# Two chunks share each level of a triangular inverse, one as a lower and one as an upper triangle

## The chip, the cores and the metric

The kernel runs on one core of a Trainium2 chip. The metric is the device time of one execution in microseconds. Engines are named as in the profile: PE is TensorE (PEld its weight loads), DVE is VectorE, ACT is ScalarE, POOL is GpSimd, SP is SyncE, which issues the loads.

## The reference

One inference step of a two-layer decoder trunk, for a prompt of 512 tokens and 8 sample tokens (520 columns in all): an attention layer and a gated DeltaNet layer, each followed by a SwiGLU. The change touches only the DeltaNet layer, whose delta rule works by head and by chunk. The kernel takes chunks of 128 tokens, four a head:

```
lmat = jnp.where(strict, jnp.einsum('nbhid,nbhjd->nbhij', kb, kc) * decay, 0.0)
tinv = lax.linalg.triangular_solve(eye + lmat, jnp.broadcast_to(eye, lmat.shape),
                                   left_side=True, lower=True)
u = tinv @ vb
w = tinv @ (kb * jnp.exp(gc)[..., None])
```

So for each head and chunk the inverse of a unit lower triangular 128 x 128 matrix is wanted; `kb` is k times beta, `decay` the exponential of the difference of two cumulated gates.

## The kernel before

Dense products (`product`, L702) multiply 128 x 1024 weight blocks into 520 columns as three products of high and low parts; a block is loaded by SP, converted on ACT (`w_hi`, L1292) and on DVE (`w_lo`, L1635). The DeltaNet layer runs as a software pipeline of ten turns, `turn(it, ...)`, which each engine runs through in an order written out by hand: a turn projects head `it` (stage g), prepares head `it - 1` (stage a: gates, norms, the inverse) and scans head `it - 2` over its four chunks (stage b, with the samples). Turn 0 has stage g alone, turn 1 no stage b, turns 2 to 7 all three (a loop of two turns each, with two jumps back), turn 8 no stage g, turn 9 stage b alone. The projections of a turn are 18 sixths of products (`product_sixth`, L969: eight matmuls of 260 columns), put at the `places` of a turn between the other matmuls; in turn 8 it is 30 sixths of the output gate.

The inverse is made by doubling: from blocks of size s on the diagonal to blocks of 2s, in seven levels, of which the first (`diag`, `one`) needs no product. All four chunks go through a level together, one matmul each. In level n, `level_p` multiplies T with the level's masked part of the matrix (`lev`, masked on POOL), on half of the columns (`by_half`, L1089); `one_plus_p` on DVE adds it to the identity (`ip`, L1986); `level_t` multiplies again for the next T, which ACT copies out (`to_t`, L1467), while PE turns the old T (`turned`, L1081) and DVE copies that as `tinvT` (L1999).

Around them, in PE's order of a turn: `gc` and `beta` (gates spread over the partitions), chunk steps `chunk_k`, `chunk_v`, `chunk_o` of stage b, `kk` (k times k, L1076), the levels, `dx` (the samples' products, L1195), `osum`, `outer`, `turn_k`, `turn_v`, `qk`. `osum` waits for `dv_lo` on DVE (the bank is read by `d_rows`, `dk_lo` and `dv_lo`, L2125 to L2128), `turn_k` for `s_new`. DVE also does the short convolution (`conv`, three taps, L1971), the chunk states (`new_state`, L2009) and `residue`. Instructions of an engine start in order, each wait holding back all that stands behind it.

## Time and profile before

| | us |
|---|---|
| median of 3 runs | 1604.59 |
| lowest and highest run | 1598.88, 1609.58 |
| the profiled execution | 1604.28 |
| its span, first to last instruction | 1602.5 |
| TensorE busy | 1507.8 (94%) |
| VectorE busy | 855.0 (53%) |
| ScalarE busy | 513.6 (32%) |
| GpSimd busy | 227.4 (14%) |

The spans of matmuls overlap, so a busy TensorE isn't one at its peak; a row of a timeline gives the start, the length to the end of the last instruction, and the idle time before with what ended it. The DeltaNet turns lie between about 700 and 1165 us.

### The profile page before, as it was taken

How to read it: one execution, taken by the hardware profiler on the slowest of the kernel's cores; microseconds unless marked ns; L12 is line 12 of the kernel's file. 1: busy time of each engine (PE TensorE's matmuls, PEld its weight loads, DVE VectorE, ACT ScalarE, POOL GpSimd, SP SyncE). 2: the span in 40 equal slices, each digit the busy share in tenths (PEclk: the TensorE clock that was granted, in tenths of full speed). 3: DMA queues.
4: the chain of work that ended last, by engine and by line, in shares of the span. 5: the costliest groups of instructions: out<-in, count | busy, mean ns of one | idle time of the engine just before them, and what ended most of it. 6: DMA issues, size and time to landing. Idle time of an engine off the chain costs nothing.

```text
span 1602.5 us, 30466 instructions
## 1 busy us (share of the span) xinstructions
PE 1507.8 (94%) x11924; PEld 1451.5 (91%) x11924; DVE 855.0 (53%) x1293; ACT 513.6 (32%) x784; POOL 227.4 (14%) x191
## 2 busy tenths in 40 slices
PE   6999999999999999968998989999999999999997
PEld 5987779999999999968987888889899999999997
DVE  5574434444344344577776776785554443443443
ACT  4222223322122122443434433443333222221233
POOL 5600002200000000212331233322020000000001
PEclk8998969999999999989999998999899999999999
DMA  6551123653464322311122211212133333333322
GB/s 183 149 144 38 50 64 95 213 175 114 134 201 138 99 84 79 92 33 48 40 59 55 69 45 41 69 54 70 49 110 92 92 92 92 92 92 92 91 76 83
DMA packets 241382, 147.71 MB, mean 92 GB/s; under 512 B 5884, under 2 KB 238865, under 8 KB 240868
## 3 DMA queue, kind: packets, MB, share of 16 engines
q1 hardware_dynamic: 239376, 140.61, 29.9%
q0 software_dynamic: 1584, 5.62, 1.1%
q8 instruction: 60, 0.98, 0.3%
q14 instruction: 30, 0.25, 0.0%
q10 hardware_dynamic: 332, 0.24, 0.0%
HBM read 137.28 MB, written 26.36 MB: 102 GB/s over the span
## 4 chain that ended last, share of the span: by engine, by line
PE 83%; DVE 10%; issue 4%; ACT 2%; DMA 1%; DVEq 0%; ACTq 0%; SPq 0%
PE acc L702 55%; PE acc L969 7%; PE aux L1089 6%; PE aux L1081 2%; PE aux L854 1%; DVE w_lo L1635 1%; DVE y L1971 1%; PE aux L1071 1%; PE acc L834 1%; PE aux L882 1%; ACT w_hi L1292 1%; PE aux L1195 1%; DVE ip L1986 1%; DVE h_lo L1642 1%; PE acc L918 1%
## 5 line engine op out<-in xcount | busy, mean ns | idle before, releaser
L1635 DVE TENSOR_TENSOR w_lo<-w_raw,w_hi 128x1024 fp32r<-128x1024 f32 x200 | 264.1, 1321 | 129.8 <-ACT w_hi L1292 123.9
L1292 ACT ACTIVATE w_hi<-w_raw 128x1024 fp32r<-128x1024 f32 x200 | 209.8, 1049 | 221.4 <-PE acc L702 183.5
L702 PE MATMUL acc<-h_hi,w_hi 128*128 128x260 f32 x1600 | 211.4, 284 | 4.7 <-ACT h_hi L1304 3.9
L702 PE MATMUL acc<-h_lo,w_hi 128*128 128x260 f32 x1600 | 210.3, 284 | 0.7 <-DVE h_lo L1642 0.7
L702 PE MATMUL acc<-h_hi,w_lo 128*128 128x260 f32 x1600 | 208.1, 283 | 0.0
L702 PEld LDWEIGHTS acc<-h_hi,w_hi 128*128 128x128 f32 x1600 | 199.5, 189 | 6.5 <-ACT h_hi L1304 4.9
L702 PEld LDWEIGHTS acc<-h_lo,w_hi 128*128 128x128 f32 x1600 | 200.1, 190 | 1.5 <-DVE h_lo L1642 1.5
L702 PEld LDWEIGHTS acc<-h_hi,w_lo 128*128 128x128 f32 x1600 | 198.9, 189 | 0.0
L2232 POOL TENSOR_TENSOR ssum<-ssum,sq 128x520 f32<-128x520 f32 x40 | 56.4, 1411 | 851.0 <-issue 734.8
L702 PE MATMUL acc<-g_hi,w_hi 128*128 128x260 f32 x928 | 124.9, 286 | 9.5 <-ACT g_hi L1331 5.1
L702 PEld LDWEIGHTS acc<-g_hi,w_hi 128*128 128x128 f32 x928 | 117.1, 191 | 12.0 <-ACT g_hi L1331 6.3
L702 PE MATMUL acc<-g_lo,w_hi 128*128 128x260 f32 x928 | 122.1, 283 | 0.0
L702 PE MATMUL acc<-g_hi,w_lo 128*128 128x260 f32 x928 | 121.1, 282 | 0.0
L1647 DVE TENSOR_TENSOR xT<-acc,xT 128x520 f32 (+1 forms) x64 | 44.7, 698 | 134.5 <-PE acc L702 133.3
L702 PEld LDWEIGHTS acc<-g_lo,w_hi 128*128 128x128 f32 x928 | 116.4, 190 | 0.0
L702 PEld LDWEIGHTS acc<-g_hi,w_lo 128*128 128x128 f32 x928 | 115.3, 188 | 0.0
L1331 ACT ACTIVATE g_hi<-gu 128x520 f32 (+1 forms) x44 | 28.1, 639 | 218.0 <-DVE gu L1667 218.0
L969 PE MATMUL acc<-h_hi,w_hi 128*128 128x260 f32 x512 | 80.8, 305 | 11.0 <-issue 6.6
L2322 POOL TENSOR_TENSOR lev<-lowT,delta 128x512 f32<-128x512 f32 x48 | 72.1, 1516 | 89.5 <-PE aux L1089 71.2
L969 PEld LDWEIGHTS acc<-h_hi,w_hi 128*128 128x128 f32 x512 | 70.0, 202 | 12.3 <-issue 7.6
L1971 DVE SCALAR_TENSOR_TENSOR y<-zc,wconv,y 128x512 f32<-128x512 f32 x72 | 77.1, 1071 | 4.9 <-DVE y L1971 2.0
L1652 DVE TENSOR_TENSOR up_n<-acc,rstd 128x520 f32<-128x520 f32 x44 | 30.8, 700 | 91.2 <-PE acc L702 91.2
(337 smaller groups left out, 2035.6 us busy)
## 6 DMA issues: line engine op xcount, KB each, us to landing
w_raw<-in_w_ffn_gate SPq DMA_DIRECT2D x44, 512.0 KB, 3.8
w_raw<-in_w_ffn_up SPq DMA_DIRECT2D x44, 512.0 KB, 3.8
w_raw<-in_w_ffn_down SPq DMA_DIRECT2D x32, 512.0 KB, 4.2
w_raw<-in_w_in_c SPq DMA_DIRECT2D x32, 512.0 KB, 4.1
w_raw<-in_w_in_a SPq DMA_DIRECT2D x16, 512.0 KB, 5.0
w_raw<-in_w_ffn_down SPq DMA_DIRECT2D x16, 384.0 KB, 3.5
w_raw<-in_w_out_a SPq DMA_DIRECT2D x8, 512.0 KB, 4.1
s_in<-in_state_gdn SPq DMA_DIRECT2D x8, 512.0 KB, 4.2
```

Of the source, the lines that this page charges most:

```text
L702: last = nc.tensor.matmul(acc[:, 2 * slot + b, 0:TH], w[:, slot, k * P:(k + 1) * P], x[:, k, b * TH:(b + 1) * TH], start=part == 0 and k == 0,
L969: last = nc.tensor.matmul(acc[:, 2 * slot + b, 0:TH], w[:, slot, k * P:(k + 1) * P], x[:, k, b * TH:(b + 1) * TH], start=j == 0 and k == 0 ...
L1081: tr = nc.tensor.transpose(aux[:, bank, c * P:(c + 1) * P], src(c), ident)
L1089: mm = nc.tensor.matmul(aux[:, bank, c * P // 2:(c + 1) * P // 2].rearrange("p (k s) -> p k s", s=1 << n), lhs(c), half_cols(x[:, c:c + 1] ...
L1292: nc.scalar.activation(w_hi[:, slot], w_raw[:, slot], ACT.Copy).then_inc(w_hi_made, 1)
L1331: nc.scalar.activation(g_hi[:, i], gu[:], ACT.Copy).then_inc(g_hi_made, 1)
L1635: nc.vector.tensor_tensor(w_lo[:, slot], w_raw[:, slot], w_hi[:, slot].bitcast(F32), ALU.subtract).then_inc(w_lo_made, 1)
L1647: nc.vector.tensor_tensor(halves(xT[:, m]), accv(slot), halves(xT[:, m]), ALU.add).then_inc(acc_read, 1)
L1652: nc.vector.tensor_tensor(halves(out), accv(slot), halves(rstd), ALU.mult).then_inc(acc_read, 1)
L1971: stage.done(f"tap_{name}{i}", nc.vector.scalar_tensor_tensor(y[:, r, 0:SEQ], zc[:, zslot, i:i + SEQ], column(wconv[:, i], r * GH + h), y[ ...
L2232: nc.gpsimd.tensor_tensor(ssum[:], ssum[:], sq[:, s], ALU.add).then_inc(ss_added, 1)
L2322: A.done(f"lev{n}", nc.gpsimd.tensor_tensor(lev[:, n % 2], lowT[:], mask, ALU.mult))
```

## The change

Chunks 0 and 2 (even) are kept transposed, as upper triangles, chunks 1 and 3 (odd) as lower ones. An even and an odd chunk then share one 128 x 128 matrix, `cmat`, in whose strict lower and strict upper triangles their entries stand, and the masks of a level take both. A level has three products of two pairs in place of three of four chunks: p (on `gmat`, the columns that `gather` adds up from both), u (a transpose of `jmat`, which ACT puts together), and t, whose result DVE adds to `t_odd` and `w_even` with row masks. ACT copies p and u out as `pmat` and `hmat`. `ip`, `bdecay`, `lowT`, `tinv` and `tinvT` go, and with them the fill of `ip` on POOL.

Besides, `betab`, `vb`, `kdec` and the decays (now per chunk, with the gate as the bias) are made on ACT; `kb` is made ahead of `kk`; the convolution's taps are put between the levels one by one; `kbg`, `rows_out` of k and `turn_k` move; a last transpose `t_turned` and its copy `t_odd` come at the end of a turn, and `gc` of the next turn waits for it; `osum`, the sixths and the levels 4 to 6 stand in another order.

The core of the diff:

```diff
-            places = [0, *range(2, 16), 18, 19, 22]
+            places = [0, *range(2, 13), 14, 15, 16, 18, 19, 22]
...
+                def pairs(name, bank, at, n, op):
+
+                    for g in range(QB // 2):
+                        last = op(aux[:, bank, at + g * n:at + (g + 1) * n], g)
+                    A.done(name, last)
...
-                    wait(ga["act"], "tinv" if n == 1 else f"t{n - 1}", ha)
+                    wait(ga["dve"], f"g{n}", ha)
                     wait(ga["pool"], f"lev{n}", ha)
-                    by_half(f"p{n}", 0, n, lambda c: lev[:, n % 2, c], tinv)
-                    if n > 1:
-                        turned(f"u{n - 1}", 1, lambda c: tinv[:, c])
+                    pairs(f"p{n}", 0, 0, P // 2, lambda out, g: nc.tensor.matmul(out, lev[:, n % 2, g], gmat[:, g * P // 2:(g + 1) * P // 2], start=True, stop=True))
+                    wait(ga["act"], f"j{n}", ha)
+                    pairs(f"u{n}", 1, 0, P, lambda out, g: nc.tensor.transpose(out, jmat[:, g], ident))
...
-                    wait(ga["dve"], f"ip{n}", ha)
-                    if n > 1:
-                        wait(ga["dve"], f"u{n - 1}", ha)
-                    if n < NL - 1:
-                        by_half(f"t{n}", 1, n, lambda c: tinvT[:, c], ip[:, n - 1])
-                    else:
-                        by_half(f"u{n}", 0, n, lambda c: ip[:, n - 1, c], tinvT, True)
+                    wait(ga["act"], f"h{n}", ha)
+                    pairs(f"t{n}", 0, P, P // 2, lambda out, g: nc.tensor.matmul(out, hmat[:, g], pmat[:, g * P // 2:(g + 1) * P // 2], start=True, stop=True))
...
-                    wait(ga["dve"], "kn", ha)
-                    by_chunk("kk", 0, cols(kn), cols(kn))
+                    wait(ga["dve"], "kb", ha)
+                    by_chunk("kk", 0, lambda c: cols(kn if c % 2 else kb)(c), lambda c: cols(kb if c % 2 else kn)(c))
...
-                    wait(ga["dve"], "one", ha)
-                    turned("t_turned", 1, lambda c: tinvT[:, c])
+                    wait(ga["pool"], "lev0", ha)
+                    pairs("u0", 1, 0, P, lambda out, g: nc.tensor.transpose(out, lev[:, 0, g], ident))
                 chunk_k(3)
                 weights_product(10)
...
+                level_p(4)
                 weights_product(16)
-                level_p(4)
+                weights_product(17)
+                level_t(4)
+                weights_product(18)
+                level_p(5)
+                weights_product(19)
+                level_t(5)
...
                     B.done("outer", mm)
-                weights_product(17)
-                level_t(4)
-                weights_product(18)
-                level_p(5)
-                weights_product(19)
-                level_t(5)
+                weights_product(20)
+                level_p(6)
...
                         wait(gb["dve"], "s_new", hb)
-                    turned("turn_k", 3, cols(kn))
...
-                if a_on:
                     wait(ga["act"], "silu_v", ha)
                     turned("turn_v", 2, cols(y[:, 2]))
                 weights_product(21)
...
                 weights_product(22)
                 if a_on:
                     by_chunk("qk", 1, cols(kn), cols(qn))
+                    turned("turn_k", 3, cols(kn))
                 weights_product(23)
+                if a_on:
+                    wait(ga["dve"], "w6", ha)
+                    pairs("t_turned", 0, 2 * P, P, lambda out, g: nc.tensor.transpose(out, t_odd[:, g], ident))
...
+                def level(n):
                     if a_on:
-                        wait(ga["pe"], "t_turned" if n == 0 else f"t{n}", ha)
-                        if n == 0:
-                            A.done("tinv", nc.scalar.activation(tinv[:].rearrange("p c m -> p (c m)"), aux[:, 1], ACT.Copy))
-                        else:
-                            A.done(f"t{n}", nc.scalar.activation(half_cols(tinv, n), packed(1, n), ACT.Copy))
+                        wait(ga["dve"], f"w{n - 1}", ha)
+                        A.done(f"j{n}", nc.scalar.activation(jmat[:].rearrange("p g (k two s) -> p (g k) two s", two=2, s=1 << n), kept(n), ACT.Copy))
+                        wait(ga["pe"], f"p{n}", ha)
+                        A.done(f"pm{n}", nc.scalar.activation(pmat[:], aux[:, 0, 0:P], ACT.Copy))
+                        wait(ga["pe"], f"u{n}", ha)
+                        A.done(f"h{n}", nc.scalar.activation(hmat[:].rearrange("p g m -> p (g m)"), aux[:, 1, 0:2 * P], ACT.Copy))
+
+                def decays(c):
+                    A.done(f"dc{c}", nc.scalar.activation(decay[:, c], decay[:, c], ACT.Exp, bias=ncol[:, c, bass.ds(ha, 1)]))
...
+                    wait(ga["pe"], "beta", ha)
+                    A.done("betab", nc.scalar.activation(halves(betab), auxv(0), ACT.Copy))
...
+                    for c in (1, 3):
+                        decays(c)
+                    wait(ga["pool"], "mask_u", ha)
+                    for c in (0, 2):
+                        A.done(f"du{c}", nc.scalar.activation(decay_u[:, c // 2], decay_u[:, c // 2], ACT.Exp, scale=-1.0,
+                                                              bias=tokcols[:, c, bass.ds(64 + ha, 1)]))
...
-                to_t(3)
+                if a_on:
+                    decays(0)
+                    decays(2)
+                level(4)
...
+                level(5)
...
+                level(6)
...
                     silu(G, "k", it, y[:, 1])
...
                 if a_on:
-                    wait(ga["dve"], "kbg", ha)
+                    wait(ga["pe"], "turn_v", ha)
+                    for c in range(QB):
+                        A.done(f"vb{c}", nc.scalar.activation(vb[:, c], aux[:, 2, c * P:(c + 1) * P], ACT.Copy, scale=tokcols[:, c, bass.ds(ha, 1)]))
+                    wait(ga["pe"], "turn_k", ha)
+                    for c in range(QB):
+                        A.done(f"kd{c}", nc.scalar.activation(kdec[:, c], aux[:, 3, c * P:(c + 1) * P], ACT.Copy, scale=edk[:, c:c + 1]))
+                    wait(ga["pe"], "t_turned", ha)
+                    A.done("t_odd", nc.scalar.activation(odd_even(t_all)[:, 1], blocks(aux[:, 0, 2 * P:]), ACT.Copy))
...
+                def gather(n):
+                    wait(A, f"w{n - 1}", ha)
+                    A.done(f"g{n}", nc.vector.tensor_tensor(gmat[:].rearrange("p (k s) -> p k s", s=1 << n), half_cols(t_odd, n), half_cols(w_even, n, True), ALU.add))
+
+                def level(n):
+                    if not a_on:
+                        return
+                    if n == NL - 1:
+                        A.done("t_first", nc.vector.tensor_copy(half_cols(odd_even(t_all)[:, 0], n), half_cols(w_even, n)))
+                    wait(ga["pe"], f"t{n}", ha)
+                    new = aux[:, 0, P:2 * P].rearrange("p (k s) -> p k s", s=1 << n)
+                    A.done(f"t{n}", nc.vector.scalar_tensor_tensor(half_cols(t_odd, n), new, row_mask(n, 0), half_cols(t_odd, n), ALU.mult, ALU.add))
+                    out = half_cols(odd_even(t_all)[:, 0] if n == NL - 1 else w_even, n, True)
+                    A.done(f"w{n}", nc.vector.scalar_tensor_tensor(out, new, row_mask(n, 1), half_cols(w_even, n, True), ALU.mult, ALU.add))
+                    if n < NL - 1:
+                        gather(n + 1)
...
+                    wait(ga["act"], "betab", ha)
+                    wait(A, "kn", ha)
+                    A.done("kb", nc.vector.tensor_tensor(kb[:], kn[:], betab[:], ALU.mult))
...
                     wait(ga["pe"], "kk", ha)
-                    wait(ga["pool"], "lev0", ha)
-                    A.done("diag", nc.vector.tensor_tensor(tinvT[:], blocks(aux[:, 0]), lev[:, 0], ALU.mult))
-                    A.done("low", nc.vector.tensor_tensor(lowT[:], blocks(aux[:, 0]), bdecay[:], ALU.mult))
-                    wait(A, "diag", ha)
-                    A.done("one", nc.vector.tensor_tensor(tinvT[:], tinvT[:], identity, ALU.add))
+                    wait(ga["act"], "du2", ha)
+                    kk = odd_even(blocks(aux[:, 0]))
+                    A.done("c_odd", nc.vector.scalar_tensor_tensor(cmat[:], kk[:, 1], -1.0, odd_even(decay)[:, 1], ALU.mult, ALU.mult))
+                    A.done("c_even", nc.vector.scalar_tensor_tensor(ceven[:], kk[:, 0], -1.0, decay_u[:], ALU.mult, ALU.mult))
+                    wait(A, "c_even", ha)
+                    A.done("cmat", nc.vector.tensor_tensor(cmat[:], cmat[:], ceven[:], ALU.add))
                 new_state(2)
                 if g_on or tail:
...
+                if a_on:
+                    wait(ga["pe"], "u0", ha)
+                    new = blocks(aux[:, 1, 0:2 * P])
+                    A.done("t0", nc.vector.scalar_tensor_tensor(t_odd, new, row_mask(0, 0), identity, ALU.mult, ALU.add))
+                    A.done("w0", nc.vector.scalar_tensor_tensor(w_even, new, row_mask(0, 1), identity, ALU.mult, ALU.add))
+                    gather(1)
...
+                if a_on:
+                    A.done("kbg", nc.vector.tensor_tensor(kbg[:], kb[:], egb[:], ALU.mult))
                 if g_on:
-                    conv(G, "q", 0, it, 0)
-                to_tT(1)
-                one_plus_p(2)
+                    conv(G, "q", 0, it, 0, range(0, 1))
+                level(1)
                 if g_on:
                     scaled(zc[:, 1, CONV - 1:], n0 + 1, 1 - par)
+                    conv(G, "q", 0, it, 0, range(1, 2))
                 if tail:
                     gate_raw_on(1)
+                level(2)
...
+                if g_on:
+                    conv(G, "q", 0, it, 0, range(2, 3))
                 if a_on:
                     A.done("qg", nc.vector.tensor_tensor(qg[:], qn[:], egb[:], ALU.mult))
-                    A.done("kb", nc.vector.tensor_tensor(kbg[:], kn[:], betab[:], ALU.mult))
-                    wait(A, "kb", ha)
-                    A.done("kbg", nc.vector.tensor_tensor(kbg[:], kbg[:], egb[:], ALU.mult))
-                to_tT(2)
-                one_plus_p(3)
+                if g_on:
+                    rows_out(G, "k", 1, it, 1 - par)
+                level(3)
                 if b_on:
...
-                    rows_out(G, "k", 1, it, 1 - par)
+                    conv(G, "k", 1, it, 1, range(0, 1))
+                level(4)
...
                 if g_on:
-                    conv(G, "k", 1, it, 1)
+                    conv(G, "k", 1, it, 1, range(1, 2))
...
-                to_tT(4)
-                one_plus_p(5)
+                level(5)
...
+                if g_on:
+                    conv(G, "k", 1, it, 1, range(2, 3))
+                level(6)
...
-            R.done("ip_ones", nc.gpsimd.tensor_copy(ip[:].rearrange("p n c m -> p (n c) m"), ident.unsqueeze(1).to_broadcast([P, (NL - 1) * QB, P])))
...
+                        mask = delta[:, G_LEVEL + n * P:G_LEVEL + (n + 1) * P].unsqueeze(1).to_broadcast([P, QB // 2, P])
+                        A.done(f"lev{n}", nc.gpsimd.tensor_tensor(lev[:, n % 2], cmat[:], mask, ALU.mult))
...
+                    wait(ga["dve"], "cmat", ha)
+                    level(0)
                     level(1)
-                    wait(ga["dve"], "one", ha)
+                    wait(ga["pe"], "u0", ha)
```

## Rows read from the trace of the kernel before

**Rows 1.** The page, part 4: the chain that ended last, by line.

```profile
PE acc L702 55%; PE acc L969 7%; PE aux L1089 6%; PE aux L1081 2%; PE aux L854 1%; DVE w_lo L1635 1%; DVE y L1971 1%; PE aux L1071 1%; PE acc L834 1%; PE aux L882 1%; ACT w_hi L1292 1%; PE aux L1195 1%; DVE ip L1986 1%; DVE h_lo L1642 1%; PE acc L918 1%
```

**Rows 2.** Windows: length, busy PE, PEld, DVE, ACT, POOL, PEclk, DMA share, GB/s.

```profile
755.00:804.97 49.97, 47.12 (x369) 44.53 (x367) 38.22 (x70) 20.91 (x38) 14.98 (x10) 0.97 0.19 50
...
909.26:957.50 48.24, 45.63 (x368) 42.99 (x366) 38.12 (x70) 20.92 (x38) 14.96 (x10) 1.00 0.22 61
```

**Rows 3.** TensorE's waits, 755 to 1062: us in total, times, longest.

```profile
PE aux L1089 <- DVE ip L1986: 10.2, 18, 0.8
...
PE acc L969 <- issue: 6.6, 2, 3.4
...
PE aux L1081 <- DVE tinvT L2079: 4.6, 6, 0.8
```

**Rows 4.** TensorE's timeline, 923 to 935: start, length, instructions, idle before.

```profile
923.97 1.20 PE L969 MATMUL acc<-h_lo,w_hi 128*128 128x260 f32 x8
...
925.93 0.66 PE L1081 MATMUL aux<-const,tinvT 128*128 128x128 f32 x4 [0.77 <-DVE tinvT L2079]
...
932.22 1.00 PE L1089 MATMUL aux<-tinv,lev 128*128 128x64 f32 x8
...
933.05 0.60 PE L1081 MATMUL aux<-const,tinv 128*128 128x128 f32 x4
...
933.50 1.84 PE L1195 MATMUL aux<-kq,s_in 128*128 128x2 f32 x16
```

**Rows 5.** Timeline of VectorE and (last row) GpSimd, 910 to 942.

```profile
910.15 1.22 DVE L1635 TENSOR_TENSOR w_lo<-w_raw,w_hi 128x1024 fp32r<-128x1024 f32 x1
...
926.05 2.05 DVE L1635 TENSOR_TENSOR w_lo<-w_raw,w_hi 128x1024 fp32r<-128x1024 f32 x1
...
931.54 0.35 DVE L2009 SCALAR_TENSOR_TENSOR state<-state,sm,aux 128x128 f32<-128x128 f32 x1 [2.28 <-PE aux L1132]
...
931.80 0.74 DVE L1971 SCALAR_TENSOR_TENSOR y<-zc,wconv,y 128x512 f32<-128x512 f32 x1
...
932.71 0.75 DVE L1971 SCALAR_TENSOR_TENSOR y<-zc,wconv,y 128x512 f32<-128x512 f32 x1 [0.16 <-DVE y L1971]
...
940.91 0.41 DVE L2125 CAST kv_rows<-aux 72x256 fp32r<-72x256 f32 x1
...
941.67 0.29 DVE L2128 TENSOR_TENSOR kv_rows<-aux,kv_rows 8x128 fp32r<-8x128 f32 x1
...
933.30 1.29 POOL L2322 TENSOR_TENSOR lev<-lowT,delta 128x512 f32<-128x512 f32 x1 [2.82 <-PE aux L1089]
```

**Rows 6.** ScalarE's timeline, 911 to 957.

```profile
911.81 0.28 ACT L1474 ACTIVATE vnew<-aux 128x128 f32<-128x128 f32 x1
...
911.97 0.65 ACT L1496 ACTIVATE sqg<-y 128x520 f32<-128x520 f32 x1
...
912.50 0.74 ACT L1479 ACTIVATE y<-zc,wconv 128x520 f32<-128x520 f32 x1
...
953.18 1.28 ACT L1487 ACT_TABLE_LOAD   x1
...
956.75 1.06 ACT L1292 ACTIVATE w_hi<-w_raw 128x1024 fp32r<-128x1024 f32 x1 [2.28 <-PE acc L969]
```

**Rows 7.** Timelines of GpSimd, VectorE and TensorE at the stage's start.

```profile
698.22 2.74 POOL L2309 COPY ip<-const 128x3072 f32<-128x3072 f32 x1
...
698.60 3.44 DVE L1635 TENSOR_TENSOR w_lo<-w_raw,w_hi 128x1024 fp32r<-128x1024 f32 x1
...
702.29 3.83 PE L969 MATMUL acc<-h_hi,w_hi 128*128 128x260 f32 x16 [3.09 <-DVE z_rows L1979]
```

**Rows 8.** TensorE's timeline at 778 to 782, and the window behind it.

```profile
778.23 1.00 PE L1089 MATMUL aux<-tinv,lev 128*128 128x64 f32 x8
...
781.48 1.21 PE L969 MATMUL acc<-h_hi,w_hi 128*128 128x260 f32 x8
...
780.00:785.00 5.00, 5.00 (x36) 4.91 (x36) 4.76 (x11) 1.31 (x3) 2.51 (x2) 0.77 0.37 97
```

More of the change, by code:

```diff
@@ L488, in build @@
         ga = {e: Steps(sem(f"heads_a_{e}"), n) for e, n in {
-            "pe": ["gc", "beta", "ss_q", "tail_v", "ss_k", "kk", "t_turned", "p1", "t1", "p2", "u1", "t2", "p3", "u2", "t3",
-                   "p4", "u3", "t4", "p5", "u4", "t5", "turn_k", "p6", "u5", "turn_v", "u6", "qk"],
-            "act": ["gcb", "egb", "sq_q", "tap_v", "sq_k", "ln_q", "rs_q", "ln_k", "rs_k", "decay", "edk", "tinv",
[4 rows of a table removed]
-            "pool": ["rowsel", "mask"] + [f"lev{n}" for n in range(NL)],
+            "pe": ["gc", "beta", "ss_q", "tail_v", "ss_k", "kk", "u0"] + [f"{x}{n}" for n in range(1, NL - 1) for x in "put"] + [
+                "p6", "u6", "turn_v", "t6", "qk", "turn_k", "t_turned"],
+            "act": ["gcb", "egb", "sq_q", "betab", "tap_v", "sq_k", "ln_q", "rs_q", "ln_k", "rs_k", "dc1", "dc3", "du0", "du2", "edk",
[4 rows of a table added]
+                    "t_first", "t6", "w6", "dkq", "dvb", "keep_k", "keep_e", "keep_c", "attT"],
+            "pool": ["rowsel", "mask", "mask_u"] + [f"lev{n}" for n in range(NL)],
         }.items()}
@@ L1140, in turn @@
                         wait(ga["dve"], "attT", hb)
+                        wait(ga["act"], "t_odd", hb)
                     spread("gc", half_r[:, P:2 * P], rowsel)
@@ L1970, in conv @@
                     for i in taps:
+                        if i and i == taps[0]:
+                            wait(stage, f"tap_{name}{i - 1}", h)
                         stage.done(f"tap_{name}{i}", nc.vector.scalar_tensor_tensor(
@@ L2030, in turn @@
                 new_state(0)
-                if a_on:
-                    wait(ga["pe"], "beta", ha)
-                    A.done("betab", nc.vector.tensor_copy(halves(betab), auxv(0)))
                 residue(1)
@@ L2185, in _ @@
             turn(0, 0, True, False, False)
[L2186 removed]
+            own(ppool, "kv_zero")
             turn(1, 1, True, True, False)
```

133 lines of the change are left out of this document (48 added, 85 removed), and 8 rows, old and new, of the table ga.

## Prediction

> **What bounds the kernel now.** I read the chain of the work that ended last first: TensorE's matmuls are nearly all of it, the dense products (L702) with 55% first, and of the DeltaNet heads' turns L969, L1089 and L1081 with 15% [rows 1]. So what counts is how long TensorE takes for a turn. Then the windows: a full turn, the one from 909.26, lasts 48.24 us, with TensorE busy 45.6, VectorE 38.1, ScalarE 20.9 and GpSimd 15.0 [rows 2]; TensorE is the bound, VectorE a busy second. Then TensorE's waits: over six full turns 10.2 us for `ip` and 4.6 for `tinvT`, 2.5 a turn; the 6.6 marked "issue" at the weight products come at the loop's two jumps back [rows 3]. Last the timeline of one turn: the inverse's matmuls stand between sixths of the weight products, which cover their round trips, at about 1.05 us each [rows 4]. From start to start the waits are longer than the page has them: the sixth at 923.97 ends its issue at 925.02, the transpose starts at 925.93, that is 0.91 and not 0.77, as the page counts from the end of the last matmul's tail. Added up like that over the turn, TensorE waits some 4.5 of 48.2 us, and works 43.7.
>
> **The change, part by part.** *TensorE's work.* Four calls on a half cost 0.83 us (932.22 to 933.05), four transposes 0.45 (933.05 to 933.50) [rows 4]. A head now has 12 groups of four half calls, 10.0, and six groups of transposes, 2.8: 12.8 us. After: 12 groups of two, 5.0, and eight of two transposes, 1.8: 6.8. Removed: 6.0 us a head, all on the path. A turn without waits is then 37.7 us. So 8 heads could give 48 us, and the waits now there 27 more. What decides is the new waits.
>
> *A level's round trip.* Now p goes out, VectorE makes `ip`, t follows, ScalarE copies T, the next p; VectorE's second copy (`u`) has until the next t. After the change the next p needs t, then t, w and g on VectorE one after the other. The nearest row for a 128-column VectorE step is `state`, 0.35 us long, its follower 0.26 behind it [rows 5]; an instruction that waits for the one before on its own engine starts 0.16 after it (the taps). So 0.26 + 0.35 + 0.16 + 0.28 for g, and some 0.35 for t's tail on TensorE and the two hand-overs: 1.4 us from the end of t's issue to p. One sixth covers 1.05: **0.35 stays open, at p3 and p5**, and p3 has 0.05 more, since GpSimd's `s_decayed` (L2344) runs beside its gather. From p to t there are j, p, pm, u, h: some 1.4 us from p's start, with ScalarE steps from 0.28 at 128 columns [rows 6] to an estimate of 0.4 at 256; p, u and a sixth fill 1.7, so t doesn't wait.
>
> *What VectorE is made to do between.* VectorE works in order, so what stands ahead of a level's t delays it.
> - p2: `new_state(3)` waits for the third chunk's product; behind it come `kbg` (0.61), a tap (0.74 and 0.16), then t1, w1, g2. 0.26 + 0.61 + 0.90 + 1.05 + 0.2 = 3.0 us after that product, of which one sixth less the product's tail, 0.85, is covered: **2.1**.
> - osum: the matmul before p4 waits for `dv_lo`, and `d_rows` to `dv_lo` take 1.05 (940.91 to 941.96) [rows 5]. They now stand behind t3, w3 and g4, and t3 is the matmul right ahead of osum; today they were done by then. 1.0 for the tail and three steps, 1.05, hand-over 0.2: **2.3**, and p4 hides in it.
> - p1: t0, w0, g1 stand behind `new_state(2)`, a conversion and `residue(3)`. The conversion takes 1.22 alone and 2.05 beside GpSimd's masks [rows 5]; GpSimd has half as much to do, but lev0 to lev2 still fall into it. Open time 0.8 to 1.6; I take **1.5**, since three masks still follow one another there.
> - kk: needs `kb`, which needs `kn`, so 0.9 more on VectorE, less 0.25 of slack: **0.65**. `lev0`, now behind kk, then meets a sixth and costs nothing; without that sixth it would cost 1.0.
> - p6: only `outer` (0.5) lies between t5 and it: **0.9**. Then turn_v waits for `s_new`, as long as a conversion, behind g6: **0.4**.
>
> The long VectorE row at 926.05 is nearly a case of the Trainium skill's rule (SBUF — State Buffer, Who interferes with whom) that a VectorE instruction with two SBUF inputs and a GpSimd one that reads SBUF exclude each other for a whole instruction. By it the conversion would wait for one half-size mask, an estimate of 0.65 us from half of the 1.29 that a mask takes today [rows 5], p1 would be open for 1.4 and the sum 0.6 us lower.
>
> Inside a turn that is 8.6 us of new waits; 37.7 + 8.6 = 46.3, against 48.2: **-1.9**, and I keep -1.8 for small gaps. Six full turns: -10.8.
>
> *The seam between turns.* ScalarE gets `betab`, `vb` and `kdec`, and j, pm, h in place of one copy a level. A 128-column step follows 0.16 after the one before (911.81 to 911.97), and a scale per partition makes a step 0.09 longer (0.74 against 0.65) [rows 6]: 0.26 each. At the turn's end `kdec` waits for turn_k, now almost the last matmul group: 4 x 0.26, `t_odd` 0.3, `kq` 0.2, the table load 1.28, a conversion 1.0, gcb 0.5, egb 0.6, hand-over 0.1: 5.0 us until `beta` may start. TensorE has for it, after turn_k's tail, the transposes, two sixths, gc and v0: 2.4. **2.6 stays open**, split between gc (which now waits for `t_odd`) and beta. Today ScalarE has 2.28 us of slack there (the conversion at 956.75, which waited for TensorE) [rows 6]. Queued behind beta on TensorE: the whole first half of the turn. Bounds: 2.2 with no charge for the scale, 3.1 with each step at its full 0.28 and the tail unhidden. It counts at the starts of turns 2, 3, 5, 7 and 8; at 4 and 6 the jump back hides it [rows 3]: +13.
>
> *Turn 1* (no second head): 6.0 of work and 5.6 of waits go (counted like those above), and 7.2 come (kk 0.9, u0 0.55, p1 0.8, p2 0.45, t2 0.75, p3 and p5 0.35 each, p4 and p6 1.4 each as nothing stands ahead of them, t6 0.3): -4.4. *Turn 8* has 30 sixths for cover: -6.0 - 1.8 + 6.5 (kk 0.65, p1 1.3, p2 1.3, osum 2.3, turn_v 0.9): -1.3. *Start:* the constant fill of `ip` on GpSimd (2.74 us) goes; the conversion beside it took 3.44 instead of 1.22, and TensorE waited 3.09 for what stands behind it [rows 7]. `rowsel` stays beside it: -1.7.
>
> *The clock.* From 780 to 785 the granted clock was 0.77 of full, so at the lower level (1.2 GHz) for part of it, right after a stretch without a sixth, from 778.2 to 781.48, filled by half calls, transposes and `dx` alone [rows 8]. That turn took 49.97 us, the one from 909.26 48.24 [rows 2]: 1.8 us for one fall, in one turn of six (those behind the jumps back apart). Now the stretch from the sixth ahead of p2 to the one behind t2 is 5 us, 2 of them idle. I expect a fall in every second turn: **+5** over six. Bounds: none, 0; two in each of seven turns (p2, and osum or the seam), 7 x 2 x 1.8 = 25.
>
> *Moved at no cost:* the conv taps split up, `kbg` and `rows_out` (VectorE sheds some 10 us a turn and gets 7), the sixths at other places (as many), the smaller masks on GpSimd. VectorE's cover ends where a level waits for it, which is counted above. No DMA is added or moved past another; SyncE's waits for `z_v`, `s3` and `s_new` keep their places.
>
> **Sum**, against the profiled execution of 1604.28 us (span 1602.5, 1.8 around it; median of the runs 1604.59): -10.8 + 13 - 4.4 - 1.3 - 1.7 + 5 = 0: 1604 us.
>
> **The rivals.** *VectorE runs early and the waits close.* For it: it has 3 us less to do each turn, and ahead of p2 and osum only a few steps. Against it: the waits at p2 and osum hang on matmuls just ahead, so an earlier VectorE would only wait longer. If a third to a half of the new waits (8.6 and 2.6) are covered, seven turns give 7 x 3.7 = 26 to 39 us: 1578 to 1565; about 1575. Chance 0.2, together with smaller closings that just pass 1%.
>
> *The clock falls in every turn, twice* (slower): for it the longer stretches without a sixth; against it, the turn from 909.26 passes that stretch today at a clock of 1.00 [rows 2]. +25 in place of +5: 1624. It decides from about 1.5 falls a turn. With it goes the other slow end, VectorE's steps on strided slices being nearer to half of a 512-column step (0.48) than to 0.35: +0.1 on three steps at five places, 1.9 a turn, 13 in all: 1617. Chance of over 1%: 0.22.
>
> *That it doesn't do what it says* is no rival: the number of matmuls is fixed by the code.
>
> **How the numbers follow.** The forecast has 0.58, the fast case 0.2, the slow one 0.22. About 1% (16 us) is what a measurement can tell from no change. Low end: sum - 4 (p1 at 0.8) - 2 (seam at 2.2) - 5 (no fall) - 6 (VectorE's steps a little shorter): 1587. High end: +13 for the steps and some 5 for more falls: 1622. What lies beyond either end is about 1 in 10 each.
>
> **What would show it.** In the profile after: level matmuls halved in number; TensorE waiting some 2 us for the gather at p2 and for `dv_lo` at osum, and some 2 for `egb` at beta; ScalarE at 26 or 27 us a turn; turns of 48 to 50 us. Wrong would be: turns of 45 and less with osum unwaited, or a clock of 0.9 in full turns. A wait for g2 that is short would refute the in-order step (`kbg` and the tap ahead of t1); no wait for `egb` would refute the seam.

## The result, and the profile after

The changed kernel is slower, by a little: the median of 20 runs is 1614.7 us (1606.45 to 1625.35), that of the kernel before over 20 runs 1605.38 us; the ratio is 1.0053, its 95% interval 1.0029 to 1.0077. Forecast were 1604 us and a range of 1587 to 1622. The time lies in the range, but the move is clear and I had said none.

The page of the profiled execution, the heads of its parts 1 and 2 and part 4:

```profile
span 1615.1 us, 29957 instructions
...
PE 1488.7 (92%) x11476; PEld 1431.3 (89%) x11476; DVE 794.6 (49%) x1318; ACT 574.3 (36%) x1000; POOL 199.7 (12%) x198
...
PEclk8998979999999999989889989998999999999999
...
PE acc L717 55%; PE acc L984 7%; PE aux L1114 2%; PE aux L869 1%; PE aux L1123 1%; PE acc L849 1%; PE aux L1086 1%; DVE w_lo L1669 1%; PE aux L1206 1%; PE aux L897 1%; ACT w_hi L1305 1%; PE aux L1225 1%; DVE y L2005 1%; PE aux L1116 1%; PE acc L1028 1%
```

The chain is the one of [rows 1], with the level matmuls (L1114, L1123) at 3% where L1089 had 6. TensorE is busy 19 us less and the span is 12.6 us longer, so it waits more; and part of what it does runs slower. Both show in the windows of two full turns (columns as in [rows 2]) and in TensorE's waits from 755 to 1062 (as in [rows 3]):

```profile
753.04:806.94 53.90, 45.57 (x309) 42.47 (x310) 31.10 (x74) 28.29 (x66) 12.09 (x12) 0.87 0.18 49
...
966.71:1017.34 50.63, 42.30 (x309) 39.81 (x310) 31.10 (x74) 28.23 (x66) 12.11 (x12) 0.93 0.20 54
```

```profile
PE aux L1114 <- DVE gmat L2020: 20.6, 18, 1.9
PE aux L1225 <- DVE kv_rows L2165: 12.0, 6, 2.0
PE aux L1086 <- ACT egb L1509: 9.3, 5, 1.9
PE aux L1091 <- DVE kb L2085: 2.1, 6, 0.4
PE aux L1086 <- ACT t_all L1610: 1.7, 5, 0.3
PE aux L1096 <- DVE s_in L2185: 1.5, 6, 0.3
```

The granted clock was 0.97 to 1.00 in full turns without a jump back before [rows 2]; now it is 0.87 to 0.93. The waits are those that the prediction named, at the named places. And the row marked "issue" [rows 3] has gone: the jumps back cost nothing now.

Cut at the `beta` of each turn (the second L1071 or L1086 of a turn in TensorE's timeline), the two profiled executions differ like this; the prediction's terms are put into the same stretches:

| stretch, us | before | after | difference | predicted |
|---|---|---|---|---|
| all before the DeltaNet stage's first transposes | 692.7 | 694.7 | +2.0 | 0 |
| from there to the first `beta` | 21.6 | 19.0 | -2.6 | -1.7 |
| turn 1, to the `beta` of turn 2 | 43.5 | 39.3 | -4.2 | -4.4 + 2.6 |
| turns 2 to 7 | 308.1 | 316.5 | +8.4 | -10.8 + 10.4 + 5 |
| turns 8 and 9, to the first output product | 100.8 | 109.8 | +9.0 | -1.3 |
| the rest | 435.8 | 435.7 | 0 | 0 |

The first row is code that the change doesn't touch. In the 14 profiles of this study it ends between 687.7 and 700.3, so a single span tells little below 1%; I read stretches. Of the seam's 13, 2.6 fall into the stretch of turn 1 and 10.4 into the next.

### The profile page after: what moved, and what is told of

Its sections match the earlier page's. It is cut to its first block, busy times and chain, and to the rows that moved or that the text cites. A ratio compares the mean times of both kernels' runs of the same rounds, so it can differ in the third digit from the quotient of the medians.

```text
span 1615.1 us, 29957 instructions
## 1 busy us (share of the span) xinstructions
PE 1488.7 (92%) x11476; PEld 1431.3 (89%) x11476; DVE 794.6 (49%) x1318; ACT 574.3 (36%) x1000; POOL 199.7 (12%) x198
## 4 chain that ended last, share of the span: by engine, by line
PE 81%; DVE 10%; issue 4%; ACT 4%; DMA 1%; ACTq 0%; DVEq 0%; POOL 0%; SPq 0%
PE acc L717 55%; PE acc L984 7%; PE aux L1114 2%; PE aux L869 1%; PE aux L1123 1%; PE acc L849 1%; PE aux L1086 1%; DVE w_lo L1669 1%; PE aux L1206 1%; PE aux L897 1%; ACT w_hi L1305 1%; PE aux L1225 1%; DVE y L2005 1%; PE aux L1116 1%; PE acc L1028 1%
## 5 line engine op out<-in xcount | busy, mean ns | idle before, releaser
L1669 DVE TENSOR_TENSOR w_lo<-w_raw,w_hi 128x1024 fp32r<-128x1024 f32 x200 | 257.2, 1286 | 146.0 <-ACT w_hi L1305 140.0
L717 PE MATMUL acc<-h_hi,w_hi 128*128 128x260 f32 x1600 | 211.9, 284 | 4.8 <-ACT h_hi L1317 4.0
L717 PE MATMUL acc<-h_lo,w_hi 128*128 128x260 f32 x1600 | 210.3, 284 | 0.7 <-DVE h_lo L1676 0.7
L717 PEld LDWEIGHTS acc<-h_hi,w_hi 128*128 128x128 f32 x1600 | 199.8, 189 | 6.8 <-ACT h_hi L1317 5.4
L1344 ACT ACTIVATE g_hi<-gu 128x520 f32 (+1 forms) x44 | 28.2, 640 | 218.0 <-DVE gu L1701 218.0
L984 PE MATMUL acc<-h_hi,w_hi 128*128 128x260 f32 x512 | 86.2, 319 | 6.4 <-ACT w_hi L1305 3.7
L984 PEld LDWEIGHTS acc<-h_hi,w_hi 128*128 128x128 f32 x512 | 75.6, 217 | 8.0 <-issue 4.3
L1340 ACT ACTIVATE gate_s<-gate_n 128x520 f32<-128x520 f32 x44 | 28.3, 642 | 145.4 <-DVE gate_n L1686 145.4
L984 PE MATMUL acc<-h_lo,w_hi 128*128 128x260 f32 x512 | 79.9, 303 | 0.0
L2350 POOL TENSOR_TENSOR lev<-cmat,delta 128x256 f32<-128x256 f32 x56 | 53.3, 963 | 191.9 <-PE aux L1114 110.4
```

What stands on the lines that cost most here:

```text
L717: last = nc.tensor.matmul(acc[:, 2 * slot + b, 0:TH], w[:, slot, k * P:(k + 1) * P], x[:, k, b * TH:(b + 1) * TH], start=part == 0 and k == 0,
L984: last = nc.tensor.matmul(acc[:, 2 * slot + b, 0:TH], w[:, slot, k * P:(k + 1) * P], x[:, k, b * TH:(b + 1) * TH], start=j == 0 and k == 0 ...
L1340: nc.scalar.activation(gate_s[:], gate_n[:], ACT.Silu).then_inc(silu_made, 1)
L1344: nc.scalar.activation(g_hi[:, i], gu[:], ACT.Copy).then_inc(g_hi_made, 1)
L1669: nc.vector.tensor_tensor(w_lo[:, slot], w_raw[:, slot], w_hi[:, slot].bitcast(F32), ALU.subtract).then_inc(w_lo_made, 1)
L2350: A.done(f"lev{n}", nc.gpsimd.tensor_tensor(lev[:, n % 2], cmat[:], mask, ALU.mult))
```

## The experiments

What each run gave is set beside the kernel before, run on the same chip; the changed kernel itself stands at 1.0053. "Turns 2 to 7" is 308.1 us before and 316.5 in the changed kernel.

### e1_p2: level 1 ahead of what stood in VectorE's queue

```diff
                     rows_out(G, "q", 0, it, par)
+                level(1)
                 new_state(3)
...
-                level(1)
```

> The changed kernel with one move on VectorE: t1, w1 and g2 (level 1) stand ahead of the last chunk state, kbg and the tap. Theory A (the wait ahead of p2 comes from what VectorE has queued ahead of t1, and the clock's fall behind it comes from that wait): TensorE's wait for the gather at p2 goes from 1.9 us to 0.4 or less, the first fall of the clock in a turn (at 830 us in the changed kernel) goes, a full turn shortens by 1.6 for the wait and some 3.5 for the clock, 5 us, seven turns: about 35 us, 1580. Theory B (the clock falls because the stretch of half as many level calls and of the samples' narrow products is thin, whatever waits stand in it): the wait goes, the clock falls all the same; 1.6 us a turn, 11 us in all, 1604. Theory C (VectorE isn't what p2 waits for): no change, 1615.

Measured: 1584.47 us, ratio 0.9872 (0.9807 to 0.9937). The wait ahead of p2 is gone, turns 2 to 7 take 288.3 us, 28.2 less, or 4.7 a turn: 1.9 for the wait, and the rest goes with the clock, which is 0.90 to 0.96 in its full turns. One turn by windows:

```profile
845.76:894.49 48.73, 42.17 (x310) 39.30 (x310) 31.97 (x74) 28.27 (x66) 11.68 (x12) 0.93 0.20 56
```

Theory A in size; but the clock still falls in each turn, and in this one it begins to (0.78 from 868 to 870) right behind the samples' narrow products, without a wait in the 6 us before. So the wait isn't its only cause. Theory C has fallen.

### e2_osum: the samples' rows ahead of level 3

```diff
-                level(3)
                 if b_on:
                     wait(gb["pe"], "dv_turned", hb)
...
                     B.done("dv_lo", ...)
+                level(3)
```

> The changed kernel with one move on VectorE: d_rows, dk_lo and dv_lo stand ahead of t3, w3 and g4. Theory A: the wait of 2.0 us ahead of osum goes, 0.6 to 0.9 of it comes back at p4 behind it, which then has only osum for cover; 1.2 us a turn for the wait, and the second fall of the clock (at 843 us) goes with it, 1.7 us in the turns that have it, but the first fall at p2 stays: 1.2 x 7 + 1.7 x 5 = 17 us, 1598. Theory B (thin stretch): the waits alone, 8 us, 1607.

Measured: 1596.1 us, ratio 0.9948 (0.9913 to 0.9983), 17 us below the changed kernel's 1.0053, as theory A has it. Turns 2 to 7: 299.5. The wait for the rows is gone from TensorE's list, and the gather is waited for 22 times in place of 18: p4 now has only osum for cover.

### e3_seam: vb and kdec back on VectorE

```diff
-                        A.done(f"vb{c}", nc.scalar.activation(vb[:, c], ...))
-                        A.done(f"kd{c}", nc.scalar.activation(kdec[:, c], ...))
+                    A.done("vb", nc.vector.tensor_tensor(vb[:], ...))     # ahead of attT
...
+                    A.done("kdec", nc.vector.tensor_tensor(kdec[:], ...)) # behind the conversion
```

> The changed kernel with vb and kdec made on VectorE again, as one 512-column step each at the turn's end (vb ahead of attT, kdec behind the conversion); ScalarE sheds 2.3 us there. If ScalarE's tail is what beta and gc wait for, the waits for t_odd (0.34) and egb (1.86) fall to about nothing: 2.2 us at each of turns 2 to 8, 13 to 15 us in all, 1598. If the tail ends in the table load and the conversions whatever stands ahead of them, or VectorE's two steps of 0.69 delay the state of the next turn by as much, no change: 1612.

Measured: 1606.06 us, ratio 1.0013 (0.9979 to 1.0047). Turns 2 to 7: 310.0, 6.5 less, half of what was expected. The waits for `egb` fall from 1.9 to 0.5, those for `t_odd` go, and v0 waits 1.0 for `kdec`, which stands behind a conversion of 1.22 us:

```profile
PE aux L1134 <- DVE kdec L2208: 5.0, 5, 1.0
PE aux L1086 <- ACT egb L1509: 2.5, 6, 0.5
```

So ScalarE's tail is what beta waited for; half of the gain went to a wait of my own making.

### e4_fill: dead matmuls in the three long waits

```diff
+                def fill(n, bank=1):
+                    if a_on and b_on:
+                        for _ in range(n):
+                            nc.tensor.matmul(aux[:, bank, TH:4 * P], ones, const[:, 0:4 * P - TH], start=True, stop=True)
...
+                fill(4, 3)                       # ahead of beta's wait
+                fill(4)                          # ahead of level_p(2)
+                fill(4)                          # ahead of osum's waits
```

> The changed kernel with its order and waits as they are, but four dead matmuls of 252 columns (about 1.8 us) put on TensorE in each of its three long waits of a full turn: ahead of p2, of osum and of beta; their results go to columns that nobody reads. No wait of the chain is any shorter. Theory A (the clock falls because TensorE idles in the waits): the granted clock of the full turns goes from 0.87 to 0.90 up to 0.98 or more, turns from 52.7 to 47.5, 5 us in each of seven: about 35 us, 1580. Theory B (the levels' own stretch is thin): the clock stays near 0.89 and the time at 1615 or, where the dead matmuls overrun the waits, above.

Measured: 1591.68 us, ratio 0.9899 (0.9859 to 0.9939): 25 us off by adding work. The steps that TensorE waits for are no shorter: from the chunk state to the gather of p2 it is 2.39 us on VectorE in the changed kernel (825.97 to 828.36) and here (826.64 to 829.03). Two full turns:

```profile
807.61:855.77 48.16, 44.53 (x334) 40.84 (x334) 31.69 (x74) 28.24 (x66) 12.04 (x12) 1.00 0.23 62
855.77:905.50 49.73, 46.07 (x333) 42.31 (x334) 31.79 (x74) 28.19 (x66) 11.81 (x12) 0.97 0.21 56
```

Turns 2 to 7 take 293.8, 22.7 less than in the changed kernel. That is what the falls of the clock cost there: 3.8 a turn. Theory A, at two thirds of the 35 us that I gave it; e6_pad, below, shows that not every filling does it.

### e10_fill_p2: the same ahead of p2 alone

> The changed kernel with the four dead matmuls ahead of p2 alone. If the idle time ahead of p2 brings the first fall of a turn, the clock of the full turns rises from 0.87 to 0.90 to some 0.95 and they shorten by about 3 us; if the samples' narrow products behind p2 are enough by themselves, the fall stays and the turns are 52 to 54 as they were.

Measured, one run: 1603.86 us; turns 2 to 7 311.3, 5.2 less, the clock 0.93 in 50 us stretches from 800 to 950. 0.9 us a turn lies between the two cases, and isn't far above the 3.1 us by which the same six turns, untouched, differ in e5_turn8. So the idle time ahead of p2 isn't enough to explain the fall; that it adds to it is likely and not shown.

### e5_turn8: two conversions of turn 8 earlier on ScalarE

```diff
+                if a_on and not g_on:
+                    convert(N_GATE + 4, 0, N_GATE // 2 + 2)
                 level(5)
...
+                if a_on and not g_on:
+                    convert(N_GATE + 5, 1, N_GATE // 2 + 2)
                 if a_on:
                     wait(ga["pe"], "turn_v", ha)   # vb, kdec, t_odd follow
```

> The changed kernel with two conversions of turn 8 earlier in ScalarE's order: the one of the fifth gate weight ahead of level 5, the one of the sixth ahead of vb, kdec and t_odd. Theory T (of the 9 us that turns 8 and 9 lost, the two waits of TensorE for w_hi, 2.0 and 1.7, and the 2.4 that the output gate's last g_lo comes later are this order): 5 to 6 us off, 1606. Rival (those waits only take up time that the clock's fall and osum's wait in turn 8 leave anyway, or the conversions wait for the loads): no change, 1612.

Measured: 1613.19 us, ratio 1.0058 (1.0027 to 1.009): the time doesn't show it. The stretch does: turns 8 and 9 take 102.75 us in place of 109.8, both waits for `w_hi` (1.99 and 1.70, below) are gone from TensorE's list, and the clock of turn 8 goes from 0.91 to 0.97. The two waits are 3.7 of the 7.1 us; the rest goes with the clock. The wait for the last `g_lo`, which the expectation had counted too, stays at 4.3 us (1.9 in the kernel before). In the same profile turns 2 to 7, which aren't touched, took 319.6, 3.1 more than in the changed kernel, by where the clock fell. Shown for the stretch, unresolved in the total. TensorE's and ScalarE's timelines of the changed kernel there:

```profile
1116.76 1.19 PE L984 MATMUL acc<-h_hi,w_hi 128*128 128x260 f32 x8 [1.99 <-ACT w_hi L1305]
...
1129.83 2.16 PE L984 MATMUL acc<-h_hi,w_hi 128*128 128x260 f32 x16 [1.70 <-ACT w_hi L1305]
...
1126.98 1.15 ACT L1608 ACTIVATE kdec<-aux,edk 128x128 f32<-128x128 f32 x4 [3.50 <-PE aux L1096]
...
1128.64 1.04 ACT L1305 ACTIVATE w_hi<-w_raw 128x1024 fp32r<-128x1024 f32 x1
```

The conversion at 1128.64 stands behind `kdec`, which waits for turn_k, one of the last matmuls of the turn.

### b_unroll: the loop of the kernel before written out

```diff
-            with pe.Fori(1, GH // 2) as i:
+            for i in range(1, GH // 2):
```

(likewise on the other engines)

> The kernel before with the loop of two turns written out straight on all engines, and nothing else. The trace of before has TensorE idle for 3.4 and 2.4 us at each jump back, marked issue, and the changed kernel has none of it. Theory J (the jump back costs the kernel before some 5.8 us each time, with the clock's fall behind it 1.5 more, and the changed kernel doesn't pay it): the straight loop takes 12 to 15 us off the kernel before, ratio 0.991 to 0.993. Rival K (the idle time at 853 to 861 is a late load or a conversion there, not the jump): no change, ratio 1.000.

Measured: 1581.89 us, ratio 0.9878 (0.9802 to 0.9953). No idle time is marked issue, and turns 2 to 7 take 287.3, 20.8 less. The two turns with a jump had been 55.38 and 55.96 us, the other four 49.2 on average: 13.0 for the jumps. The other 7.8, 1.3 in each turn, come with the loop too (47.50 us a turn at a clock of 1.00); I didn't follow them further. Rival K has fallen.

### e6_pad: the changed kernel's TensorE loop as long as before

```diff
+                            nc.tensor.matmul(aux[:, bank, TH:TH + 2], ones, const[:, 0:2], start=True, stop=True)
...
+                fill(10, 3)   # and fill(10) ahead of p2 and of osum
```

> The changed kernel with ten dead matmuls of two columns in each of the three long waits of a full turn (ahead of p2, osum and beta), which makes TensorE's loop of two turns as long as the one before the change: some 1590 instructions in place of 1350, against 1580 before. Theory J2 (the change made the loop short enough to stay in TensorE's instruction memory, so that the jump back loads nothing): the idle time marked issue comes back at the two jumps, 5 to 8 us each, and the instruction loads between 750 and 1062 go from 5 back to some 24. Rival (the jump is free because TensorE waits for ScalarE there anyway): the loads may come back, but no idle time at the jumps beyond the waits for t_odd and egb. The time itself is muddied by the dead matmuls, which overrun their waits by some 0.3 us each and may hold the clock.

Measured, one run: 1610.47 us. Nothing is marked issue and the loads don't come back: J2 has fallen. The loads of instructions from 750 to 1062 (queue, kind: packets, MB, share), in the kernel before, the changed one and this one:

```profile
q8 instruction: 24, 0.39, 0.5%
q14 instruction: 15, 0.12, 0.1%
```

```profile
q8 instruction: 5, 0.08, 0.1%
q14 instruction: 5, 0.04, 0.0%
```

```profile
q8 instruction: 7, 0.11, 0.2%
q14 instruction: 5, 0.04, 0.0%
```

The run also answers a question of e4_fill. Its narrow matmuls fill the same three waits, so that TensorE is busy nearly throughout, and the clock stays at 0.87 to 0.93 and turns 2 to 7 at 314.9 us. One turn by windows:

```profile
799.42:853.38 53.96, 51.41 (x372) 49.38 (x371) 31.09 (x74) 28.49 (x65) 11.95 (x12) 0.87 0.18 52
```

So it isn't idle time alone that the clock falls behind: with the same waits filled, e4_fill has it at 0.97 to 1.00 and this run doesn't.

### e8_shift and e11_shift2: the kernel before, its loops moved

```diff
+            for _ in range(14):     # TensorE, ahead of turn 0: e8 and e11
+                nc.tensor.matmul(aux[:, 3, 0:2], ones, const[:, 0:2], start=True, stop=True)
...
+            for k in range(14):     # VectorE, ahead of turn 1: e11 alone
+                nc.vector.memset(vb[:, 0, k:k + 1], 0.0)
```

> The kernel before with nothing changed but 14 dead matmuls of two columns, 56 TensorE instructions, ahead of the first turn, where TensorE waits for the first projection anyway: the loop of two turns keeps its 1590 instructions and starts 55 further on. Counted in the 16 KB pieces in which the instruction loads come (256 instructions), the loop of before reaches over 8 pieces with its last two instructions in the eighth; now it lies in 7, as it did in the changed kernel with dead matmuls (also some 1590 instructions, no reload); the changed kernel's own lies in 6. Theory L (what the jump back costs the kernel before is where its loop lies, not its length): no idle time marked issue at the jumps, instruction loads between 750 and 1062 from 24 to about 7, the 5 to 8 us of each jump gone, 15 to 20 us in all, ratio 0.988 to 0.991. Rival M (the length, or what TensorE waits for at the seam, decides): loads and idle time as before, ratio 1.000.

> The kernel before with the 14 dead matmuls ahead of the first turn and, besides, 14 dead one-column memsets on VectorE ahead of the second turn: VectorE's loop of two turns keeps its 317 instructions and starts 13 further on, where the changed kernel's (313 long) starts. With the matmuls alone TensorE's loads at the jumps and its idle time there had gone, but three 8 KB loads a jump were left, VectorE stood idle for 2.3 and 1.3 us and TensorE waited 3.8 for it. Theory L2 (VectorE's loop, too, reloads only for where it lies): the 8 KB loads between 750 and 1062 go from 15 to about 5, the two turns behind the jumps from 53 to 48.5, 9 to 10 us in all, ratio 0.990 to 0.995. Rival (the 8 KB loads are another engine's, or the loop's length decides): loads and turns as with the matmuls alone, ratio 1.003.

Measured: e8_shift 1608.06 us, ratio 1.0027 (0.9993 to 1.0062); e11_shift2 1598.77 us, ratio 0.9973 (0.9942 to 1.0004). The loads, of e8_shift and of e11_shift2:

```profile
q8 instruction: 7, 0.11, 0.2%
q14 instruction: 15, 0.12, 0.1%
```

```profile
q8 instruction: 7, 0.11, 0.1%
q14 instruction: 5, 0.04, 0.0%
```

In e8_shift TensorE's loads and its idle time at the jumps go, but VectorE stands still in its place, as its timeline there has it (the profile marks 1.30 of it as issue and puts the 2.26 ahead of it down to ScalarE), and TensorE waits up to 3.8 us for its `betab`:

```profile
862.45 1.22 DVE L1637 TENSOR_TENSOR w_lo<-w_raw,w_hi 128x1024 fp32r<-128x1024 f32 x1
865.92 0.70 DVE L1654 TENSOR_TENSOR zc<-acc,rstd 128x520 f32<-128x520 f32 x1 [2.26 <-ACT sqg L1498]
...
869.25 0.70 DVE L2035 COPY betab<-aux 128x520 f32<-128x520 f32 x1 [1.30 <-issue]
```

In e11_shift2 that goes as well: the two turns behind the jumps take 51.1 and 49.7, and turns 2 to 7 298.9, 9.2 less than before. The time falls by less, since the dead instructions and a slower start cost 4.7 ahead of turn 2 (23.5 and 46.3 us where before has 21.6 and 43.5). L and L2 hold for the loads: neither loop became shorter, each was only moved. For the times both were misses. L's ratio of 0.988 to 0.991 was one because I hadn't seen that VectorE reloaded too; L2 had 48.5 us for the turns behind the jumps and a ratio of 0.990 to 0.995.

### e7_all and e9_best: the moves together

e7_all is e1, e2, e3 and e5 in one; e9_best has, besides, `d_rows` to `dv_lo` right behind `do` (the last tap, `qg` and the rows of k behind level 3) and `kdec` ahead of the conversion.

> The four moves together on the changed kernel: level 1 ahead of the last chunk state, the rows of the samples ahead of level 3, vb and kdec on VectorE, turn 8's conversions earlier. If the long waits and the clock's falls behind them are what the change lost: waits left of about 1 at p1, 0.7 at p4, 0.6 at p6, 0.35 each at kk, p3 and p5; the clock at 0.97 to 1.00, full turns of 42 to 44 us, 8 to 10 shorter than in the changed kernel: 50 to 60 us, with turn 8 another 6: about 1550. Rival: the moves only hand the wait on, VectorE (33 us a turn, its waits in order) closing in on kk, p1, p4 and p6, and the clock falls behind one of those: turns of 46 or more, 1570 or above.

> The four moves together with two more on VectorE: the rows of the samples right behind do (the last tap, q's product and the rows of k behind level 3), and kdec ahead of the turn's last conversion. In the kernel with four moves TensorE still waits 1.1 us ahead of osum and 1.0 for kdec at v0. Theory: both fall to 0.2 or less, 0.5 comes back at p4, full turns from 44.4 to 42.9, 10 us over seven, ratio 0.962. Rival: turns stay at 44 since the wait goes to egb and p4.

Measured: e7_all 1560.36 us, ratio 0.9693 (0.962 to 0.9767), faster than both kernels. Full turns are 44.4 us at a clock of 1.00, turns 2 to 7 266.6, 49.9 less than in the changed kernel. e9_best 1573.55 us, ratio 0.9812 (0.9759 to 0.9864): the two waits went, 1.45 came at p5 and 1.5 for `egb`, and the clock fell again. A turn of each by windows, then the waits in e9_best's:

```profile
802.45:846.93 44.48, 39.26 (x309) 36.58 (x310) 32.72 (x76) 26.15 (x58) 11.89 (x12) 1.00 0.22 63
```

```profile
803.40:849.80 46.40, 40.56 (x310) 37.96 (x310) 33.66 (x76) 26.18 (x58) 12.17 (x12) 0.96 0.22 60
```

```profile
837.66 0.65 PE L1114 MATMUL aux<-gmat,lev 128*128 128x64 f32 x4 [1.45 <-DVE gmat L2015]
...
849.80 0.39 PE L1086 MATMUL aux<-rowsel,half_r 128*128 128x260 f32 x1 [1.58 <-ACT egb L1509]
```

The rival's case for e9_best: a wait handed on, and larger where it arrived.

## Why the prediction was wrong, step by step

**TensorE's work and the new waits: right in kind, and in sum.** TensorE's timeline of the turn from 807 to 861, and VectorE's ahead of p1 and p2:

```profile
806.94 0.51 PE L1086 MATMUL aux<-rowsel,half_r 128*128 128x260 f32 x2 [1.86 <-ACT egb L1509]
...
822.67 0.65 PE L1114 MATMUL aux<-gmat,lev 128*128 128x64 f32 x4 [0.95 <-DVE gmat L2020]
...
828.71 0.66 PE L1114 MATMUL aux<-gmat,lev 128*128 128x64 f32 x4 [1.90 <-DVE gmat L2020]
...
829.56 3.41 PE L1206 MATMUL aux<-kq,s_in 128*128 128x2 f32 x16
...
834.17 2.08 PE L984 MATMUL acc<-h_hi,w_hi 128*128 128x260 f32 x8
...
842.00 1.22 PE L1225 MATMUL aux<-sq,const 128*128 128x260 f32 x4 [2.00 <-DVE kv_rows L2165]
...
846.49 1.21 PE L984 MATMUL acc<-h_lo,w_hi 128*128 128x260 f32 x8
847.79 0.65 PE L1114 MATMUL aux<-gmat,lev 128*128 128x64 f32 x4
```

```profile
819.76 1.35 DVE L1669 TENSOR_TENSOR w_lo<-w_raw,w_hi 128x1024 fp32r<-128x1024 f32 x1
...
826.24 0.70 DVE L2133 TENSOR_TENSOR kbg<-kb,egb 128x520 f32<-128x520 f32 x1
826.85 0.75 DVE L2005 SCALAR_TENSOR_TENSOR y<-zc,wconv,y 128x512 f32<-128x512 f32 x1
827.72 0.35 DVE L2029 SCALAR_TENSOR_TENSOR tw<-aux,delta,tw 128x128 f32<-128x128 f32 x1
...
828.36 0.29 DVE L2020 TENSOR_TENSOR gmat<-tw 128x128 f32<-128x128 f32 x1
```

`kbg` and the tap stand ahead of t1, as said, and p2 waits 1.90 (2.1 predicted), osum 2.00 (2.3), p1 0.95 (1.5), p6 0.58 (0.9), kk 0.34 (0.65), turn_v 0.26 (0.4), the seam 0.34 + 1.86 = 2.20 (2.6). ScalarE is busy 28.3 us a turn where I had 26 or 27; VectorE has 7 us less to do than before (31.1 for 38.1), not 3. The conversion beside the masks of p1 took 1.35 (819.76), 0.13 above its 1.22 alone: the rule of the Trainium skill (SBUF — State Buffer, Who interferes with whom) would have it wait for a whole mask, 0.65 by my estimate, and the row doesn't show that. At p3 no wait shows, since the sixth ahead ran at 1.2 GHz in this turn (834.17, 2.08 us for 1.20); p5 starts 1.30 after its sixth (846.49 to 847.79), 0.25 more than the 1.05 that a sixth covers, for 0.35. Added up as the page has them the waits are 8.2 us, where I had 11.2; but the page counts from the end of the tail, and the prediction from the end of the issue, by which p2 waits 2.06 (825.60 + 1.05 to 828.71) and most of the others 0.15 more as well. The turn as a whole came out: with the clock nearly held, in e4_fill, it is 293.8 / 6 = 49.0 us on average, and the prediction's 48.2 - 1.8 + 2.6 is 49.0. The slower steps that the slow rival had on VectorE didn't come: they took 0.35 (827.72), and half of a 512-column step is 0.37 by [rows 5], not the rival's 0.48.

**"The clock: +5" was the step that failed most.** It is 22.7 over the six turns, by e4_fill. I had written "a fall in every second turn", and put the two falls a turn among the rivals; five of the six turns have a clock of 0.87 or 0.90, that is 10 to 14 us at the lower level (1.2 GHz). The windows around p2, 2 us each:

```profile
827.00:829.00 2.00, 0.29 (x3) 0.30 (x3) 1.84 (x5) 0.42 (x1) 0.00 (x0) 1.00 0.38 85
829.00:831.00 2.00, 2.00 (x14) 2.00 (x13) 0.92 (x2) 1.28 (x3) 1.06 (x1) 0.57 0.70 210
831.00:833.00 2.00, 2.00 (x11) 2.00 (x11) 0.00 (x0) 0.00 (x0) 0.00 (x0) 0.50 0.00 0
...
847.00:849.00 2.00, 1.91 (x17) 1.71 (x17) 1.97 (x5) 0.94 (x3) 0.00 (x0) 1.00 0.00 0
```

By the 0.57, a mean of 1.00 and 0.50, the clock falls at about 829.3, right behind the idle stretch and ahead of the narrow products, which take 3.41 us for the 1.84 of [rows 4]. It is at 1.00 again from 840 to 842, where TensorE waits at osum, and at half once more from 843 to about 846. The price of a fall, 1.8, I had from a turn in which it was short [rows 8]. That the same stretch passed at 1.00 before [rows 2] was the argument against, and it didn't carry: the stretch had twice the matmuls and no wait of 1.9 in it.

**"At 4 and 6 the jump back hides it" failed, and to the good.** The jumps cost 13.0 us before and nothing after; e11_shift2, which keeps the loop and ends the loads, gives 9.2 of it. I had read them in [rows 3], taken them as given, and not asked what they were. I had also read only part of them: besides the 6.6 us there, TensorE's waits of the kernel before have

```profile
PE aux L1124 <- issue: 4.7, 2, 2.4
```

This gain hid most of the clock's loss.

**"Turn 8: -1.3" left out a queue.** I counted the waits of turn 8 as those of a full turn and didn't walk through ScalarE's order there: two conversions that TensorE needs stand behind level 5 and behind `kdec`. e5_turn8 gives back 7.1 of the 10.3 that were missed. Of the other 3, TensorE's longer wait for the last `g_lo` (4.3 us for 1.9) would make 2.4; why it comes later was not followed.

**Turn 1** came out at -4.2 for -1.8, the **start** at -2.6 for -1.7: with the fill of `ip` gone, TensorE's wait for `z_rows` fell from 3.09 [rows 7] to 1.54. Neither was taken apart further.

In sum, from 0 to +12.6 in the profiled pair: clock +18, turns 8 and 9 +10, jumps -13, turn 1 and start -3, 2 ahead of the stage, and -1 left over. The forecast was near the truth by luck: misses of opposite sign nearly cancelled. The slow rival had the right mechanism, clock falls in every turn, and nearly the right price, and I gave it 0.22.

## What to carry to other kernels

Halving a step's work on TensorE buys nothing where that work was the cover for another engine's round trip: walk through each in-order queue for what stands ahead of the step that TensorE waits for, in the odd first and last turns too; four moves in such queues (e7_all) turned a ratio of 1.0053 into 0.9693. A wait of TensorE can be paid twice, since the clock can fall behind it: cost a new wait of 2 us with the low clock that may follow, and try whether dead work in the wait gives it back (here e4_fill's did and e6_pad's didn't). Idle time marked "issue" at a loop's jump is a cost of its own: look at the instruction loads before taking it as fixed.
